# V transposed once in the second projection instead of in every attention tile

**Profile.** The page is one execution under the profiler, slowest core; times in us unless marked ns, Lnnn a source line. Parts: engine busy times, 40 slices in busy tenths (PEclk is TensorE's granted clock), DMA queues, the critical chain, the costliest instruction groups (busy, mean ns, idle before and its releaser), DMA issues.

```text
span 1518.3 us, 31662 instructions
## 1 busy us (share of the span) xinstructions
PE 1469.9 (97%) x10668; PEld 1409.0 (93%) x10668; DVE 1042.4 (69%) x2254; ACT 709.0 (47%) x1584; POOL 258.1 (17%) x199
## 2 busy tenths in 40 slices
PE   7999999999999999999899999999988999999999
PEld 7999999999899999998899999999976788878888
DVE  7987866765698888888863453534377877767771
ACT  5432432336887777772352341433335444434440
POOL 0011111101344444341440000000001111111110
PEclk9999999999999999999999999999999999999999
DMA  6565655569855555556522202212264244423312
GB/s 238 169 211 198 219 178 202 198 225 334 280 169 171 153 168 163 160 164 209 161 62 81 96 30 91 77 52 92 64 196 130 80 111 121 121 80 102 96 50 77
DMA packets 202711, 219.35 MB, mean 144 GB/s; under 512 B 60496, under 2 KB 189264, under 8 KB 202576
## 3 DMA queue, kind: packets, MB, share of 16 engines
q1 hardware_dynamic: 190448, 208.27, 43.7%
q10 hardware_dynamic: 12128, 9.39, 1.9%
HBM read 132.56 MB, written 85.30 MB: 143 GB/s over the span
## 4 chain that ended last, share of the span: by engine, by line
PE 62%; DVE 5%; ACT 2%; issue 2%; DMA 1%; SPq 0%; ACTq 0%; POOL 0%; DVEq 0%
PE s_banks L791 22%; PE bank L1754 10%; PE bank L1465 10%; PE s_banks L1432 5%; PE s_banks L1687 3%; PE bank L1448 3%; PE bank L791 2%; PE bank L1702 2%; PE bank L1736 2%; ACT m_p L1950 2%; PE bank L1740 1%; DVE m_nmax L1808 1%; PE bank L1705 1%; DMA r_x<-xT_dram 1%; DMA x_dram<-r_x 1%
## 5 line engine op out<-in xcount | busy, mean ns | idle before, releaser
L1950 ACT ACTIVATE m_p<-s_banks,m_nm 128x192 f32<-128x192 f32 (+2 forms) x264 | 106.1, 414 | 185.8 <-DVE m_nm L1812 185.5
L1754 PE MATMUL bank<-m_y_hi,w_hi_a 128*128 128x256 f32 (+1 forms) x512 | 150.7, 294 | 2.8 <-DVE w_lo_a L911 2.1
L1754 PE MATMUL bank<-m_y_lo,w_hi_a 128*128 128x256 f32 (+1 forms) x512 | 145.6, 284 | 0.0
L1754 PE MATMUL bank<-m_y_hi,w_lo_a 128*128 128x256 f32 (+1 forms) x512 | 145.5, 284 | 0.0
L791 PE MATMUL bank<-a_hi,w_hi_a 128*128 128x352 f32 x384 | 123.7, 322 | 1.3 <-DVE a_out L691 1.1
L791 PE MATMUL bank<-a_hi,w_lo_a 128*128 128x352 f32 x384 | 124.0, 323 | 0.0
L791 PE MATMUL bank<-a_lo,w_hi_a 128*128 128x352 f32 x384 | 123.9, 323 | 0.0
L791 PE MATMUL s_banks<-b_hi,w_hi_b 128*128 128x352 f32 x336 | 110.8, 330 | 0.0
L1465 PE MATMUL bank<-r_y_hi,w_hi_a 128*128 128x264 f32 x384 | 109.3, 285 | 0.6 <-ACT r_std L1360 0.6
L1465 PE MATMUL bank<-r_y_lo,w_hi_a 128*128 128x264 f32 x384 | 109.1, 284 | 0.0
L1465 PE MATMUL bank<-r_y_hi,w_lo_a 128*128 128x264 f32 x384 | 108.9, 283 | 0.0
(11 more groups left out here) (224 smaller groups left out, 4624.3 us busy)
## 6 DMA issues: line engine op xcount, KB each, us to landing
w_raw_b<-weights_dram SPq DMA_DIRECT2D x26, 512.0 KB, 4.6
w_raw_a<-weights_dram SPq DMA_DIRECT2D x25, 512.0 KB, 4.6
sga_dram<-a_out SPq DMA_DIRECT2D x48, 176.0 KB, 2.9
r_xc_hi<-xc_hi_dram SPq DMA_DIRECT2D x32, 264.0 KB, 3.0
r_xc_lo<-xc_lo_dram SPq DMA_DIRECT2D x32, 264.0 KB, 3.3
r_xc<-xc_dram SPq DMA_DIRECT2D x32, 264.0 KB, 3.8
r_sg<-sga_dram SPq DMA_DIRECT2D x32, 264.0 KB, 3.6
r_x<-xT_dram SPq DMA_DIRECT2D x64, 132.0 KB, 2.1
```

Of the source, the lines that this page charges most:

```text
L1754: mm = nc.tensor.matmul(out_bank(ts, blk)[:, 0:width], w[pw][:, kt * P:(kt + 1) * P], (m.y_hi, m.y_lo)[px][tp][:, kt, 0:width], start=(n = ...
L1950: nc.scalar.activation(m.p[:, q, k, v0:192], s_banks[:, 2 * q + e, bp * 192 + v0:(bp + 1) * 192], ACT.Exp, bias=m.nm[:, q, k:k + 1], accum ...
```

**Timings so far.**

| | before |
|---|---|
| median of three runs | 1520.12 us (1519.57 to 1522.78) |
| profiled execution, its time | 1520.08 us |
| its span | 1518.3 us |
| TensorE matmuls, busy | 1469.9 us (97%) |
| VectorE / ScalarE / GpSimd, busy | 1042.4 / 709.0 / 258.1 us |
| matmuls in 846 to 888 us, the second projection | 262, TensorE busy 42.00 of 42.00 us |
| TensorE busy, 1104 to 1110 us | 2.18 of 6.00 us, granted clock 0.79 |
| TensorE busy, 1146 to 1152 us | 3.90 of 6.00 us, granted clock 0.72 |

**Task.**

```python
def _band_attend(q, k, v, sink):          # chunk c reads chunks c-2, c-1, c
    ...
    o = _sink_attention(qc, kb, vb, sink, key_pos >= 0)

def _sink_attention(q, k, v, sink, valid):
    s = jnp.einsum('bnqhgd,bnkhd->bnhgqk', q, k) * (HEAD_DIM ** -0.5)
    ...
    p = jnp.exp(s - m)
    denom = jnp.sum(p, axis=-1, keepdims=True) + jnp.exp(sk - m)
    return jnp.einsum('bnhgqk,bnkhd->bnqhgd', p / denom, v)

def _layer_b(x, k_att, v_att, ...):
    u = _rmsnorm(x, norm_g) @ w_in
    q, gate = jnp.split(u, 2, axis=-1)
    q = _rmsnorm(q.reshape(bsz, t, N_HEADS, HEAD_DIM), q_norm)
    o = ...                                # 64 sample tokens, 2048 prompt tokens
    return x + (o * jax.nn.silu(gate)) @ w_out
```

**Change tried.** In b1, V is read from DRAM 128 tokens at a time, transposed by TensorE into bank 5, copied by ScalarE and written to a new DRAM array vt, which has one row for each token. Of every 16 passes, read, transpose, copy and write of one block stand at passes 0 to 3, of the next at 4 to 7, then at 8 to 11 and 12 to 15. The old V (v0) takes passes 12 to 15 of the first tile, and the last 64 tokens take passes 0 to 3 of the last tile. The attention loads rows of vt into m.v and m.v_last; m.vt, its transposes and its copies are gone. The squares of the queries have one buffer instead of two, so that memory for the blocks is found. The core of the diff:

```diff
                     if m.first_weights:
                         stage_store(eng, s, j)
                         stage_load(eng, s, j)
+                    else:
+                        read_turn(eng, s, j)
+                        write_turn(eng, s, j)
 
...
+        def turns(s, j, step):
+
+            if not isinstance(s, int):
+                return [j // 4] if j % 4 == step else []
+            if s == 1:
+                return [3] if j == 12 + step else []
+            return [0] if s == PN and j == step else []
+
+        def turned(s, i):
+
+            if isinstance(s, int):
+                return 0 if s == 1 else 4 * (PN - 2) + 1
+            return s * 4 + (i - 7)
+
+        def turn_width(s):
+
+            return SAMPLE if isinstance(s, int) and s == PN else P
+
+        def read_turn(eng, s, j):
+            for i in turns(s, j, 0):
+                n, width = turned(s, i), turn_width(s)
+                need(eng, b1.v_turned, n)
+                if isinstance(s, int) and s == 1:
+                    eng.wait_ge(r.k_stored, 16 * RN)
+                    eng.wait_ge(r.v_stored, 16 * RN)
+                    src = A["v0"]
+                elif isinstance(s, int):
+                    src = A["v"][:, TOTAL - width:TOTAL]
+                else:
+                    src = A["v"][:, cols(s * 512 + (i * P - 1024), width)]
+                eng.dma_start(b1.v_in[:, 0:width], src).then_inc(b1.v_read, 16)
+
+        def turn(eng, s, j):
+            for i in turns(s, j, 1):
+                n, width = turned(s, i), turn_width(s)
+                eng.wait_ge(b1.v_read, n * 16 + 16)
+                need(eng, b1.v_copied, n)
+                if isinstance(s, int) and s == 1:
+                    eng.wait_ge(r.kstd_done, RN)
+                nc.tensor.transpose(bank[5][0:width, 0:P], b1.v_in[:, 0:width], ident[:, :]).then_inc(b1.v_turned, 1)
+
+        def copy_turn(eng, s, j):
+            for i in turns(s, j, 2):
+                n, width = turned(s, i), turn_width(s)
+                eng.wait_ge(b1.v_turned, n + 1)
+                need(eng, b1.v_written, n * 16)
+                nc.scalar.activation(b1.v_out[0:width, :], bank[5][0:width, 0:P], ACT.Copy).then_inc(b1.v_copied, 1)
+
+        def write_turn(eng, s, j):
+            for i in turns(s, j, 3):
+                n, width = turned(s, i), turn_width(s)
+                eng.wait_ge(b1.v_copied, n + 1)
+                if isinstance(s, int):
+                    dst = A["vt"][0:P, :] if s == 1 else A["vt"][WINDOW + TOTAL - width:WINDOW + TOTAL, :]
+                else:
+                    dst = A["vt"][cols(s * 512 + (i * P - 1024 + WINDOW), width), :]
+                eng.dma_start(dst, b1.v_out[0:width, :]).then_inc(b1.v_written, 16)
+
         def attention_sync(eng):
+            def values_rows(s, par):
+
+                at = 0 if isinstance(s, int) and s == 0 else (s - 1) * AT + SAMPLE
+                if isinstance(s, int) and s == 0:
+                    eng.dma_start(m.v[0][:, 0, :], A["vt"][0:P, :]).then_inc(m.v_loaded[0], 16)
+                elif isinstance(s, int) and s == 1:
+                    new = at + WINDOW
+                    eng.dma_start(m.v[1][HEAD:P, 1, :], A["vt"][new:new + HEAD, :]).then_inc(m.v_loaded[1], 16)
+                    eng.dma_start(m.v[1][:, 2, :], A["vt"][new:new + P, :]).then_inc(m.v_loaded[1], 16)
+                    eng.dma_start(m.v[1][:, 3, :], A["vt"][new + HEAD:new + HEAD + P, :]).then_inc(m.v_loaded[1], 16)
+                else:
+                    for k in range(2):
+                        rows = A["vt"][cols(at + k * CHUNK, 2 * P), :].rearrange("(a p) d -> p a d", p=P)
+                        eng.dma_start(m.v[par][:, k:4:2, :], rows).then_inc(m.v_loaded[par], 16)
+
+            def last_rows(s, par):
+
+                at, n = (WINDOW, 1) if isinstance(s, int) and s == 0 else ((s - 1) * AT + (SAMPLE + WINDOW), 4)
+                rows = A["vt"][cols(at, n * CHUNK), :].rearrange("(a p) d -> p a d", p=CHUNK)
+                for e in range(2):
+                    eng.dma_start(m.v_last[par][e * HEAD:(e + 1) * HEAD, e, 0:n, :], rows).then_inc(m.v_loaded[par], 16)
+
...
-                        eng.dma_start(m.vt[par][:, w0:w0 + width], A["v"][:, cols(at - WINDOW + w0, width)])\
-                           .then_inc(done, 16)
+                        values_rows(s, par)
+                        if not first:
+                            last_rows(s, par)
...
                 for stored in b1.stored:
                     eng.wait_ge(stored, 16 * NB)
+                eng.wait_ge(b1.v_written, 16 * (4 * (PN - 2) + 1))
                 tile(0, 0)
+                values_rows(0, 0)
                 tile(1, 1)
 
             def gate_sample():
-                eng.wait_ge(b1.proj_done, 2 * NB * (PN - 1) + NB - 1)
+                eng.wait_ge(b1.proj_done, 2 * NB * (PN - 1) + NB)
                 tile_gate(0, 0)
+                last_rows(0, 0)
+                last_rows(1, 1)
+
 
             def gate_first():
                 eng.wait_ge(b1.qms_done, PN)
+                eng.wait_ge(b1.v_written, 16 * (4 * (PN - 2) + 2))
                 tile_gate(1, 1)
 
             def unit(s, par, i):
...
-                if i == 0:
-                    eng.wait_ge(m.va_done, s + 1)
-                    eng.wait_ge(m.vb_done, s + 1)
+                if isinstance(s, int) and (s, i) == (0, 0):
+                    eng.wait_ge(b1.std_done, PN)
+                    eng.wait_ge(b1.v_copied, 4 * (PN - 2) + 2)
                 for k in range(4):
                     nc.tensor.transpose(bank[4][:, k * P:(k + 1) * P], m.p[:, i % 2, k, 0:P], ident[:, :])
                 for e in range(2):
...
                     mm = nc.tensor.transpose(bank[5][:, e * P:(e + 1) * P], last, ident[:, :])
                 mm.then_inc(m.t_done, 1)
 
-            def transpose_v(s, par):
-
-                before = unit_of(s, 0)
-                need(eng, m.pta_done, before)
-                need(eng, m.ptb_done, before)
-                loaded(eng, s, par)
-                if isinstance(s, int) and s == 0:
-                    eng.wait_ge(b1.std_done, PN)
-                if isinstance(s, int) and s == 1:
-                    eng.wait_ge(m.v_zero, 1)
-                pairs = 2 if isinstance(s, int) and s == 0 else 5
-                for k in range(min(pairs, 4)):
-                    nc.tensor.transpose(bank[4][:, k * P:(k + 1) * P], m.vt[par][:, k * CHUNK:k * CHUNK + P], ident[:, :])
-                k = pairs - 1
-                nc.tensor.transpose(bank[5][:, 0:P], m.vt[par][:, k * CHUNK:k * CHUNK + P], ident[:, :])
-                nc.tensor.transpose(bank[5][0:HEAD, P:2 * P], m.vt[par][:, pairs * CHUNK:(pairs + 1) * CHUNK], ident[:, :])\
-                  .then_inc(m.vt_done, 1)
-
             def values(s, par, i):
                 u, (j, n) = unit_of(s, i), divmod(i, 2)
                 eng.wait_ge(m.pta_done, u + 1)
                 eng.wait_ge(m.ptb_done, u + 1)
-                eng.wait_ge(m.va_done, s + 1)
-                eng.wait_ge(m.vb_done, s + 1)
+                eng.wait_ge(m.v_loaded[par], s * 32 + 48)
+                if isinstance(s, int) and s < 2:
+                    eng.wait_ge(m.v_zero, (2, 6)[s])
...
-                if i == 0:
-                    transpose_v(s, par)
 
             def after_queries(s, j):
+                turn(eng, s, j)
...
-            def read_v(s, par):
-                n = 1 if isinstance(s, int) and s == 0 else 4
-                eng.wait_ge(m.vt_done, s + 1)
-                pairs = bank[4][:, 0:n * P].rearrange("p (a b) -> p a b", a=n)
-                copied = nc.scalar.activation(m.v[par][:, 0:n, :], pairs, ACT.Copy)
-                if n > 1:
-                    if isinstance(s, int) and s < 2:
-                        eng.wait_ge(m.v_last_zero, s + 1)
-                    nc.scalar.activation(m.v_last[par][HEAD:P, 1, 0:3, :], pairs[HEAD:P, 1:4, :], ACT.Copy)
-                    copied = nc.scalar.activation(m.v_last[par][0:HEAD, 0, 0:2, :], pairs[0:HEAD, 2:4, :], ACT.Copy)
-                copied.then_inc(m.va_done, 1)
-
...
             def after_queries(s, j):
+                copy_turn(eng, s, j)
...
```

More of the change, by code:

```diff
@@ L140, in build @@
         const_pool = sem("const_pool")
-        spread_made = sem("spread_made")
         lw_step = sem("lw_step")
@@ L193, in project_memory @@
                 if heads:
-                    b(f"{tag}_gap0", [P, 2048 - 3 * PT])
-                    m.q2, m.qacc = b(f"{tag}_q2", [P, 2, PT]), b(f"{tag}_qacc", [P, PT])
+                    m.v_in, m.v_out = b(f"{tag}_v_in", [P, P]), b(f"{tag}_v_out", [P, P])
+                    b(f"{tag}_gap0", [P, 744])
+                    m.qacc = b(f"{tag}_qacc", [P, PT])
+                    b(f"{tag}_gap1", [P, 344])
+                    m.q2 = b(f"{tag}_q2", [P, PT])
                 else:
@@ L219, in project_memory @@
                 m.q2_done, m.q2_added = sem(f"{tag}_q2_done"), sem(f"{tag}_q2_added")
```

(44 more changed lines are left out.)

**Effect.** New time over old: 1.0114, so slower.

The changed kernel takes 1537.87 us (median of four runs, 1534.89 to 1540.41) against 1520.65 us of the kernel before in the same comparison: 1.14% slower, ratio 1.0114 with a 95% interval of 1.0091 to 1.0137. The profiled execution took 1535.94 us, its span is 1534.2 us.

The account below looks back on a forecast made before the run. TensorE was taken to bound both the second projection and the attention. 17 us gained against 26 to 27 us of cost gave some 9 to 10 us slower: 1530 us, range 1517 to 1541 us.

Parts of the forecast that it names:

- The gain in the attention: Attention: nine groups of V transposes leave TensorE, with waits before and behind them and clock dips; 17 us gained.
- clock dips: Attention: the lowered clock beside the removed waits goes too; no separate size given, part of the 17 us gained.
- up to 9.7 us of waits: Attention: 7.0 us of waits before the V transposes and 2.7 us behind V copies go; some of the 7.0 reappears.
- a group of V transposes: Attention: each of nine removed groups, 52 transposes in all, counted at about 0.65 us, 6 us in all.
- The last tile: Last projection tile: the read of pass 0 lands late behind start's issues; 10 us of waiting, 2 us of lowered clock.
- The other reads: Second projection: late reads stall TensorE 1.2 to 2.5 us in five tiles, 9 us, plus 1 us for pass 8.
- pass 8: Second projection: waiting for the reads of pass 8 was to cost 1 us more.
- The transposes: Second projection: 18 added transposes inside TensorE's gapless stretch cost 4 us with their bubbles.

**Why the prediction was right, and what it left out.**

**The main cause.** The changed kernel is 17 us slower because TensorE, which had no gap in the second projection, stands there for V blocks whose reads SyncE issues too late in its own order. The trace of the changed kernel has six such waits, 21.9 us together. With every read issued at the head of its pass and nothing else altered, the waits were gone and the kernel took 1507.70 us: 30.2 us less than the changed kernel, and 0.8% less than the kernel before (ratio 0.9921, interval 0.9904 to 0.9937). The time before, 1520 us, lies between the two, so where the reads stand in the order decides the sign of the change.

**The gain in the attention: right in size, its make-up only in part.** The forecast was 17 us, from the removed transposes, the waits around them, and the clock dips beside those. Measured from the first to the last score matmul, the attention shrank from 383.0 to 364.4 us, by 18.6 us, and it stayed at 364.4 us when the V reads were issued early. TensorE's idle time in it fell by 5.9 us (19.7 to 13.8), where up to 9.7 us of waits were to go: the waits for copies of probabilities at the values matmul grew from 4.1 to 7.0 us, which the forecast had expected without a number. The other 12.7 us are busy time: 52 matmuls fewer, and a granted clock of 1.00 instead of 0.98, which on 363 us of busy time is about 7 us by the rounded figures. No run separated these two. One of the dips that are gone did not stand behind V work: before, TensorE was idle twice for 1.6 us between 1336 and 1343 us, both times released by nothing that the profile shows, and the clock fell; in the changed kernel it is idle for 1.9 and 1.2 us at the same place, and the clock stays at 1.00. The rows, before and after (length, busy time of PE, PEld, DVE, ACT and POOL, granted clock, DMA share, GB/s):

```profile
1336.00:1342.00 6.00, 2.88 (x20) 1.65 (x19) 2.71 (x7) 0.61 (x4) 0.00 (x0) 0.80 0.15 49
1342.00:1348.00 6.00, 5.92 (x37) 5.59 (x37) 2.42 (x7) 1.83 (x8) 0.73 (x1) 0.63 0.01 3
...
1348.20:1364.20 16.00, 12.84 (x120) 11.08 (x117) 10.18 (x29) 6.51 (x30) 1.48 (x2) 1.00 0.17 52
```

From one unit's scores to the next (1338.65 to 1349.06 us before, 1359.70 to 1366.74 us after) it is 10.4 us before and 7.0 us after. Of these 3.4 us a group of V transposes is 0.65 us by the forecast's own count; for the other 2.7 us it gives no reason, and the runs leave open why the clock stayed up.

**The last tile: right.** The forecast was 10 us of waiting and 2 us of lowered clock, since the read stands behind the landing of the last vt write and all loads of the first two attention tiles. It waited 9.2 us. With this read alone moved ahead of them the kernel took 1524.64 us, 13.2 us less than the changed one, and the stretch from the last sum of squares to the first score 31.7 us instead of 43.5.

**The other reads: near in sum, not in detail.** The forecast was 1.2 to 2.5 us at pass 12 in each of five tiles, and 1 us for pass 8. Four tiles waited 1.4 to 1.5 us, pass 8 never. In the first tile it was 6.9 us: there SyncE issues ten stores of the states (794.57 to 800.83 us) between the head of the pass and the read, and the forecast had carried a later tile's order over to it. Together the waits were 12.7 us, where 10 had been counted.

**The transposes: right.** They had been put at 4 us. A kernel that leaves out the reads, transposes, copies and writes in the projection, and fills the new array with V by two plain copies, took 1504.76 us, 2.9 us less than the one with all reads early.

**What was left out: the squares' buffer, 5 to 8 us.** The change also halves the buffer of the query squares, and the prediction did not price it. ScalarE then waits for VectorE to add each square before it makes the next. In the first tile VectorE has little to spare (additions there last up to 2.72 us instead of 0.52), the chain falls behind, and TensorE waits 4.0 us for the head sum. With two buffers again the kernel took 1530.26 us instead of 1537.87, 7.6 us less; by the traces the first five tiles of the projection took 333.0 us instead of 339.6. That kernel holds the V blocks as well, in a gap that the kernel before leaves unused, so the buffer need not have been halved. In the kernel without V work in the projection, which keeps the one buffer, they took 320.5 us, 4.8 us more than before the change.

**Why the loss was 17 us and not 9.5.** By stages, the forecast's sum has 14 us more in the first five tiles (10 us of waits, 4 us of transposes), 12 us more in the last tile and 17 us less in the attention. Measured were 23.9, 11.6 and 18.6 us. So the miss lies in the first five tiles: the squares' buffer, the first tile's longer wait, and the lowered clock behind that wait. The range, 1517 to 1541 us, held it by its width; no term of the sum stood for it.

**The clock behind a long wait.** After the two long waits the granted clock is at its lower level. Windows of the changed kernel (length, busy time of the engines, granted clock, DMA share, GB/s):

```profile
800.00:806.00 6.00, 0.00 (x0) 0.00 (x0) 1.21 (x3) 0.50 (x1) 0.00 (x0) 0.71 0.63 158
806.00:811.00 5.00, 4.39 (x16) 4.39 (x17) 0.00 (x0) 0.00 (x0) 0.00 (x0) 0.50 0.27 95
...
1085.00:1094.00 9.00, 0.05 (x1) 0.00 (x0) 0.77 (x2) 0.76 (x2) 0.00 (x0) 0.73 0.80 171
1094.00:1099.00 5.00, 4.76 (x17) 4.77 (x18) 0.00 (x0) 0.00 (x0) 0.00 (x0) 0.50 0.00 0
1099.00:1104.00 5.00, 5.00 (x32) 5.00 (x31) 0.96 (x2) 0.66 (x2) 0.00 (x0) 0.95 0.03 6
```

In the 5 us after the wait of 9.2 us the clock is 0.50, which is 1.2 GHz, and 17 matmuls run instead of the 32 of the next 5 us. Fifteen matmuls at 0.16 us make an estimated 2.4 us on top of the wait itself. The Trainium skill, "TensorE: Matmul & The Clock Gate", Part 1, knows just these two levels, 1.2 and 2.4 GHz, and holds idleness to be what throttles the array; the trace agrees here (0.50 right behind the wait, 0.95 in the 5 us after that).

The Trainium skill, "DMA: Bandwidth & Descriptors", "Rules for kernel authors", says of overlapping transfers with compute: "Issue the DMA early, do compute, wait on its semaphore late". The runs agree, with 30.2 us between late and early issue of the same 18 reads.

**What to carry to other kernels.**

When a read for a busy engine goes onto a queue that is issued in order, cost it by what stands before it there, waits and issues together, and not by its landing time: here the landing took 1.9 us in the median, and one place in the order cost 12 to 13 us. Check each part of a loop that is peeled (first and last tile) on its own, because its extra stores and loads stand in that same order. And price the buffer that a change takes away to find room, above all in the stretch where the two engines that share it are busiest; look for unused room first.

**What the runs showed of the hardware that was not expected.**

The waits cost more than their length: 21.9 us of waits for V were worth 30.2 us when they were taken away, part of which is the lower clock after the two long ones. Issuing adds up as well: on SyncE the fifteen loads in front of the last read took 9.9 us (1080.31 to 1090.18), 0.66 us each on average. And a read behind such a burst also landed later: the two late reads took 4.1 and 4.0 us from the start of their issue to the transpose (802.54 to 806.61, 1090.22 to 1094.23), against 1.9 us in the median from issue to landing of all eighteen.
